# One loop over all steps in TensorE's general path of the experts, in a kernel of four transformer stages

## The diff under test

On TensorE alone, the general path's two nested levels (a loop over 8 pairs with the 4 or 8 steps of a pair written out) become one loop over all 32 or 64 steps with one step written out. The semaphore values that a step waits for are the same ones, now computed from one index. ScalarE's and VectorE's parts of the path keep their two levels.

```diff
                     pe.wait_ge(rest["comb_spread"], TT + PAIRS)
-                    with pe.Fori(0, PAIRS) as i:
-                        for step in range(steps):
-                            pe.wait_ge(rest["loaded"], i * (steps * 16 * (2 * fc + 1)) + (step + 1) * 16 * (2 * fc + 1))
-                            for half, w in enumerate((ALL_GATE, ALL_UP)):
-                                for k in range(KD):
-                                    ins = pe.matmul(work[0][:, half * T:(half + 1) * T], w[:, k, :], HT[:, k, :],
-                                                    start=k == 0, stop=k == KD - 1)
-                            ins.then_inc(rest["summed"], 1)
-                            pe.wait_ge(rest["act"], i * steps + (step + 1))
-                            for b in range(4):
-                                n, t = b // 2, b % 2
-                                ins = pe.matmul(acc[b][:, :], ALL_ACT[:, t * P:(t + 1) * P], ALL_DOWN[:, n * W:(n + 1) * W],
-                                                start=False, stop=False)
-                            ins.then_inc(rest["steps_done"], 1)
+                    with pe.Fori(0, PAIRS * steps) as i:
+                        pe.wait_ge(rest["loaded"], i * (16 * (2 * fc + 1)) + 16 * (2 * fc + 1))
+                        for half, w in enumerate((ALL_GATE, ALL_UP)):
+                            for k in range(KD):
+                                ins = pe.matmul(work[0][:, half * T:(half + 1) * T], w[:, k, :], HT[:, k, :],
+                                                start=k == 0, stop=k == KD - 1)
+                        ins.then_inc(rest["summed"], 1)
+                        pe.wait_ge(rest["act"], i + 1)
+                        for b in range(4):
+                            n, t = b // 2, b % 2
+                            ins = pe.matmul(acc[b][:, :], ALL_ACT[:, t * P:(t + 1) * P], ALL_DOWN[:, n * W:(n + 1) * W],
+                                            start=False, stop=False)
+                        ins.then_inc(rest["steps_done"], 1)
```

## The computation

```python
# stages 1 and 2 (D_EXPERT = 256)
hg = jnp.einsum('td,edf->tef', t, w_gate)
hu = jnp.einsum('td,edf->tef', t, w_up)
act = jax.nn.silu(hg) * hu * combine[..., None].astype(t.dtype)
y = jnp.einsum('tef,efd->td', act, w_down)
...
# stages 3 and 4 (MOE_FF = 512)
for e in range(MOE_EXPERTS):
    hdn = jax.nn.silu(t @ w_gate[e]) * (t @ w_up[e])
    y = y + combine[:, e:e + 1] * (hdn @ w_down[e])
```

## Where the time went without the edit

| | |
|---|---|
| median of 3 runs | 1628.85 us (1628.65 to 1634.98) |
| profiled execution | 1629.47 us |
| its span | 1627.7 us |
| mean granted TensorE clock | 0.961 of full speed |
| TensorE matmul busy | 1511.6 us (93%), 7088 instructions |
| VectorE, ScalarE busy | 549.5 us (34%), 339.7 us (21%) |
| instruction queues | q8: 64 packets, 1.05 MB; q14: 25 packets, 0.20 MB |
| chain that ended last | PE 78%, DMA 15%, DVE 4%, issue 1%, ACT 1% |

### One profiled run, no edit

The page is one execution under the profiler, slowest core; times in us unless marked ns, Lnnn a source line. Parts: engine busy times, 40 slices in busy tenths (PEclk is TensorE's granted clock), DMA queues, the critical chain, the costliest instruction groups (busy, mean ns, idle before and its releaser), DMA issues.

```text
span 1627.7 us, 16716 instructions
## 1 busy us (share of the span) xinstructions
PE 1511.6 (93%) x7088; PEld 852.7 (52%) x7088; DVE 549.5 (34%) x1022; ACT 339.7 (21%) x735; POOL 132.8 (8%) x73
## 2 busy tenths in 40 slices
PE   5999999999699999999989998999888998999985
PEld 2686874454267787454436444434335764443322
DVE  2583245422555225642141033121104354221113
ACT  3113231311211312131122123111002243111101
POOL 0004630000000820000000000000002000000000
PEclk8999999799799999989989998999999999999998
DMA  9885344799456741579936425999998433899994
GB/s 388 361 323 233 126 186 169 307 388 414 194 232 251 265 155 53 209 308 391 416 149 215 173 104 213 428 425 428 429 426 323 155 129 151 334 430 425 430 425 210
DMA packets 34569, 462.71 MB, mean 284 GB/s; under 512 B 4432, under 2 KB 4560, under 8 KB 6160
## 3 DMA queue, kind: packets, MB, share of 16 engines
q1 hardware_dynamic: 31376, 447.34, 67.4%
q0 software_dynamic: 3104, 14.12, 2.7%
HBM read 458.29 MB, written 3.15 MB: 283 GB/s over the span
## 4 chain that ended last, share of the span: by engine, by line
PE 78%; DMA 15%; DVE 4%; issue 1%; ACT 1%; SPq 0%; DVEq 0%; ACTq 0%
PE work L743 15%; PE work L561 12%; DMA ring<-in_stream 9%; PE work L544 7%; PE work L796 7%; PE acc L561 7%; DMA area<-in_stream 6%; PE acc L544 5%; PE work L700 4%; PE work L553 3%; PE acc L778 3%; PE work L1224 2%; PE acc L1369 2%; PE work L1027 1%; PE acc L1049 1%
## 5 line engine op out<-in xcount | busy, mean ns | idle before, releaser
L743 PE MATMUL work<-ring,area 128*64 128x512 f32 x832 | 186.2, 594 | 10.2 <-DMA ring<-in_stream 10.1
L561 PE MATMUL work<-ht_sb,ring 128*128 128x256 f32 x576 | 129.3, 384 | 1.3 <-DMA ring<-in_stream 1.3
L743 PEld LDWEIGHTS work<-ring,area 128*64 128x64 f32 x832 | 58.4, 137 | 129.3 <-issue 108.9
L2353 DVE SCALAR_TENSOR_TENSOR area<-area,comb_slot,work 128x256 f32<-128x256 f32 (+1 forms) x32 | 19.7, 614 | 299.1 <-ACT area L1592 299.1
L561 PEld LDWEIGHTS work<-ht_sb,ring 128*128 128x128 f32 x576 | 109.7, 192 | 20.5 <-issue 3.6
L561 PE MATMUL acc<-ht_sb,ring 128*128 128x256 f32 x512 | 114.0, 381 | 0.0
L743 PE MATMUL work<-area 128*64 128x512 f32 x448 | 100.9, 594 | 7.6 <-DMA area<-in_stream 7.6
L561 PEld LDWEIGHTS acc<-ht_sb,ring 128*128 128x128 f32 x512 | 96.1, 190 | 16.1 <-issue 3.3
L2365 DVE TENSOR_TENSOR area_r<-work,area_r 128x512 fp32r<-128x512 f32 x64 | 44.2, 691 | 171.8 <-ACT area_r L1600 139.3
L796 PE MATMUL work<-area 128*64 128x512 f32 x384 | 89.2, 607 | 0.0
L1592 ACT ACTIVATE area<-work 128x256 f32<-128x256 f32 (+1 forms) x32 | 15.7, 491 | 342.6 <-PE work L743 342.6
(11 more groups left out here) (326 smaller groups left out, 1930.3 us busy)
## 6 DMA issues: line engine op xcount, KB each, us to landing
ring<-in_stream SPq DMA_DIRECT2D x133, 2048.0 KB, 12.0
area<-in_stream SPq DMA_DIRECT2D x60, 2048.0 KB, 11.6
cst<-in_stream SPq DMA_DIRECT2D x19, 2048.0 KB, 16.6
ln_sb<-in_ln_vecs POOLq DMA_DIRECT2D x8, 1024.0 KB, 11.8
rel_rows<-mt_sb POOLq DMA_DIRECT2D x1, 2048.0 KB, 49.5
cst<-in_consts POOLq DMA_DIRECT2D x1, 1465.5 KB, 13.2
x_sb<-in_x SPq DMA_DIRECT2D x1, 1024.0 KB, 16.2
area<-rel_rows POOLq DMA_DIRECT2D x8, 128.0 KB, 2.8
```

The costliest lines, as they stand in the source:

```text
L561: ins = pe.matmul(dst, w[:, k, c0:c0 + n], src[:, k0 + k, :], start=k == 0, stop=k == ks - 1)
L743: ins = pe.matmul(banks[half][e * CAP:(e + 1) * CAP, :], tokens[:, k, at:at + CAP], w[:, kk, e, half * W:(half + 1) * W], start=k == 0, st ...
```

## On the chip

New time over old: 0.9978, so close to no change.

| | before | after |
|---|---|---|
| median | 1628.59 us (20 runs, 1624.86 to 1634.98) | 1624.82 us (20 runs, 1621.90 to 1628.26) |
| ratio | | 0.9978, 95% interval 0.9969 to 0.9986 |
| profiled execution, its span | 1629.47 us, 1627.7 us | 1622.02 us, 1620.2 us |
| mean granted TensorE clock | 0.961 | 0.969 |
| packets of the first instruction queue (16,384 bytes each) | 64 | 60 |

The gain is 3.8 us by the medians. The two profiled executions differ by 7.5 us, but 2.5 us of that is there before the first changed branch is reached, so the pair of spans must not be read as the gain.

What follows compares the result with a forecast made beforehand. TensorE, busy 93% of the span, bounds the kernel, with DMA in later experts. Removable: 7.4 us (stages one, two), nothing (three), at most 1.87 (four), 9.3 us; about a third expected: 1628.85 - 3 = 1625.9 us, range 1619.5 to 1630.5.

Steps and rivals of the forecast that it cites:

- The gaps before the last scatters are instructions that come late behind a jump: TensorE before the last scatters of the four expert stages: 11.7 us in 5 gaps are late instructions behind a jump.
- the place of branch and target in the blocks decides: TensorE's branches: the target's place in the fetched code matters beside the distance; no size of its own.
- A jump still costs something when it is short: TensorE's shortened branches in the four expert stages: each jump still costs something; no size for each.
- about a third of the 9.3 us goes: Four expert stages: 9.3 us is what full removal of the gaps could give; about a third, 3 us, expected.
- All of stages one and two, nothing of stage three, up to 1.87 us of stage four could be gained: Full removal of the gaps: 7.4 us from stages one and two, nothing in three, at most 1.87 us in four.
- VectorE starts only on these sums: Stages one and two: VectorE's next work starts only on the scatter's sums, so full removal could give 7.4 us.
- ScalarE's own gap and table load ended last there: Stage three: ScalarE's gap until 1232.09 us and 1.28 us table load end later than the scatter; gain nothing.
- A second gap behind each shifted branch: TensorE, slower side: shifted code adds gaps like the 1.54 us one; three are 4.6 us, 1633.5 us; no chance given.
- Faster by over 0.5%: Whole kernel: a gain of over 0.5% would take nearly all of the gaps before the last scatters.

## Afterwards

### Why the prediction was right on the time and wrong on two of its sizes

The main cause. The general path is never run with these inputs; each of the four expert stages only branches over it. TensorE's code comes in blocks of 256 instructions (one 16,384-byte packet each), and a branch of 496 or 824 instructions led to a block whose fetch had not begun: TensorE then stood at the last scatter, the work on which the stage's norm waits, five times for 1.5 to 3.0 us, 11.7 us in all. A branch of 250 instructions lands in the block that has already been fetched, in three stages of four. The number that shows it: with the one-loop form kept and only the never-executed length put back behind it, all gaps returned and the kernel took 1627.99 us beside 1628.03 us for the kernel before (ratio 1.0002, interval 0.9989 to 1.0015), where the changed kernel's ratio is 0.9978 (0.9969 to 0.9986).

Point by point:

- *The gaps before the last scatters are instructions that come late behind a jump.* Right. The gaps went with the distance and came back with it. With all distances kept and the code moved by 56 places, stage one's gap went and one of 1.48 us appeared in stage two. So the place of branch and target in the blocks decides, as the prediction supposed, and distance counts because it sets the place.
- *A jump still costs something when it is short, so about a third of the 9.3 us goes.* Wrong for three stages of four, and so in the size. Of 11.7 us of gaps 9.2 us went. Three short branches cost nothing that can be seen: with stage one's branch alone left out the kernel took 1619.39 us, and with all four left out 1619.71 us. Stage one was the exception: its branch stands within a few instructions of the start of a block and spans almost one block, so that the next block, requested at that moment, was needed at once; the packet started at 422.2 us and work at 424.72 us.
- *All of stages one and two, nothing of stage three, up to 1.87 us of stage four could be gained.* Too large. Averaged over two profiles each, the four stage ends took 51.8 us with the long branches (52.28 and 51.33, the second from the one-loop kernel with the branched-over length put back) and 46.4 us with the short ones (46.55 and 46.29): 1.5 us in stage one, 2.2 in two, 0.5 in three and 1.2 in four, 5.4 in sum for 9.2 us of gaps. The step that failed is that VectorE starts only on these sums. In the kernel before it still had a product of its own to do in the first part of a gap, and worked on the first columns during stage one's second one, so that it waited 2.28 and 0.99 us in stage one, beside gaps of 2.88 and 1.54, 2.37 us in stage two, beside 2.97, and 1.28 us in stage four, beside 1.87:

```profile
428.33 0.69 DVE L2057 TENSOR_TENSOR xn_sb<-acc,cst 128x512 f32<-128x512 f32 x1 [2.28 <-PE acc L778]
...
431.46 0.69 DVE L2057 TENSOR_TENSOR xn_sb<-acc,cst 128x512 f32<-128x512 f32 x1 [0.99 <-PE acc L778]
...
831.46 0.69 DVE L2057 TENSOR_TENSOR xn_sb<-acc,cst 128x512 f32<-128x512 f32 x1 [2.37 <-PE acc L778]
...
1614.04 0.69 DVE L2053 SCALAR_TENSOR_TENSOR x_sb<-x_sb,acc 128x512 f32<-128x512 f32 x1 [1.28 <-PE acc L778]
```

  Stage three gave little because ScalarE's own gap and table load ended last there, as foreseen: TensorE's scatter started 7.5 us earlier in the second profile, 5.0 us of which was already there, and the next norm's transposes came only 0.5 us earlier still. Even that 0.5 us is no sure gain: in kernels without any gap there, stage three's end took 8.22 to 8.75 us, beside 8.68 and 8.77 with the gap.
- *A second gap behind each shifted branch, 1633.5 us, as the way to the other side.* It did not come. In the changed kernel TensorE has a single wait named "issue", the kept one of stage one. With the code moved by 56 places a new one did appear (1.48 us in stage two), and it cost nothing there (7.60 us beside 7.54).
- *Faster by over 0.5% takes nearly all of the gaps.* Borne out: without any gap for instructions, with one or all of the branches left out, the kernel was only just 0.5% faster (ratios 0.9951 and 0.9948).
- *Not foreseen: part came back as clock.* In the 216 matmuls behind stage one's end the changed kernel took 62.05 us where the long branches took 59.9 us, 2.1 us more, which is more than stage one's 1.5 us gain. In that stretch TensorE had one more window of 3.4 us at half clock (at 473.9 us and 475.2 us in its two profiles), which at half speed costs 1.7 us. In all, 11.1 and 11.4 us of that stretch ran at the lower level, beside 6.3 and 6.2 us with the long branches; half of the difference of 5.0 us is 2.5 us. Behind stage two it took 0.9 us more (48.9 beside 48.0 us), with 13.6 and 13.7 us at the lower level beside 11.5 and 12.1. So 5.4 - 2.1 - 0.9 = 2.4 us that can be followed to the gaps. The stretch ahead of stage four's end took 1.1 us less (374.3 beside 375.3 us), the other stretches between the stages 0.6 us less, and the start, ahead of any changed branch, 1.0 us less. That is the 5.0 us by which the spans of these two pairs of profiles differ, more than the 3.8 us of the medians; two profiles of each are too few to say which of these last parts belong to the change. Two misses of size worked against each other: more of the gaps went than forecast, and less of it reached the end. That 3 us came so close to 3.8 us is in part luck.
- *The clock over the whole span.* It was not lower: the mean granted clock was 0.9665 and 0.9662 in the changed kernel's runs (20 and 12), 0.9624 and 0.9629 in two sets of runs of the kernel before (22 and 17), and 0.9627 with the length put back (10). So the shorter code lost clock in two stretches and got it back in others, where it was worth less: in the stretch to stage two's end 10.2 us ran at the lower level instead of 17.1, and the time fell by 0.3 us (327.3 beside 327.7). How much of the 3.8 us came through the clock is open.

What the kept gap in stage one is worth was shown from the other side: with that branch left out the kernel took 1619.39 us, 5.1 us under the changed kernel on the same chip (1624.49 us). 1.8 us of it is at the stage's end (11.94 beside 13.8 us) and 2.4 us in the stretch behind it (59.6 beside 62.05 us), where the low-clock window is absent; the other 0.9 us is not traced. With all four branches kept and the code moved by 56 places, which took the gap out of stage one, both stretches came out short too (11.93 and 60.13 us), so it is the gap and not the branch that costs this.

Open: why that window comes. It was there in the three profiles in which stage one's end took 13.0 to 14.0 us, and absent in the two where it took over 15 us and the three where it took 11.9 us. That is a coincidence in time and not a tested cause.

### To carry to other kernels

Code that is never run can cost time when a branch leads over it: look for waits named "issue" behind a branch, lay the instruction queue's packets beside them, and shrink or move what lies between branch and target until the target lies in the next block with some lead (24 places more took 1 us off a 2.5 us gap). The length of a gap is not the gain from removing it: follow it to the next work of the other engines, since 9.2 us of gaps were 5.4 us at the stage ends. And compare stretches between the same instructions in both traces, since the clock can take back behind a stage what was won in it.

### What the runs showed of the hardware

- From the start of a 16,384-byte instruction packet to TensorE's next work 2.2 to 2.7 us passed in the 14 gaps of these profiles, though the packets themselves took 0.9 to 1.2 us there.
- A branch over 250 instructions whose target's block had arrived cost nothing that can be seen (three of them: 1619.39 us, none: 1619.71 us; the ends of stages two and four 7.54 and 16.82 us with them, 7.53 and 16.82 without).
- A branch can stall twice: in stage one of the kernel before, the target lay 5 matmuls (10 instructions with their loads) from the end of its block, and the next block's packet, started at 428.2 us, let work go on at 430.63 us.
- 56 waits for a value already reached, put where TensorE is idle for 9 us, left its first matmul at 9.7 us, beside 9.1 to 9.5 us in the kernels without them, and moved the place of all later code.
